# Prompt attention and sample attention in one stage, with one order of steps for every engine

### Which function is being tuned?

```python
def dsa_block(q, qi, wi, q_pos, k_all, v_all, ki_all, key_pos, n_sel):
    ...
    _, sel = lax.top_k(score, n_sel)
    valid = jnp.take(key_pos, sel) <= q_pos[None, :, None]
    ...
    s = jnp.einsum('bqhd,bqkhd->bhqk', q, kg, preferred_element_type=f32) * (HEAD_DIM_ATT ** -0.5)
    s = jnp.where(valid[:, None], s, -jnp.inf)
    p = jax.nn.softmax(s, axis=-1)
    o = jnp.einsum('bhqk,bqkhd->bqhd', p.astype(vg.dtype), vg, preferred_element_type=f32)
    return o.astype(q.dtype)
...
    k_past = cache_k[l][page_table].reshape(bs, past, N_HEADS_ATT, HEAD_DIM_ATT)
    v_past = cache_v[l][page_table].reshape(bs, past, N_HEADS_ATT, HEAD_DIM_ATT)
```

### Which lines change?

Both stages become one. `attention_order()` lists the steps of each with a weight, and merges the two lists so that both advance by the same share; TensorE, ScalarE, VectorE and the queue of key loads all follow the merged order. PSUM and SBUF are divided: prompt scores get two banks of 512 columns (before: four), transposed probabilities two banks shared with the row of reciprocals and the output (before: three and one), transposed keys and transposed weights share two banks (before: four and one), and sample scores have one bank in chunks of 256 keys (before: two in chunks of 512). There is one buffer of transposed probabilities (before two) and one of sample scores (before two). A page unit is 2 pages instead of 4, in rings of 4 as before. Queries of the prompt are read one tile at a time. From tile 4 on, the maximum of a prompt item is taken in two parts and joined.

```diff
         self.lengths_at = self.words - 5800
-        self.kv_at = self.z_at + 2 * SEQ
...
+HALF_KEYS = 2 * PAGE
+
+
+def attention_order():
+
+
+    items = [(t, hp) for t in range(NT) for hp in range(H // 2)]
+    chunks = lambda n: range(-(-(items[n][0] + 1) * P // 512))
+    prompt, sample = [], []
+
+    def scores(n):
+        return [(("score", n, c), 0.56 * min(512, (items[n][0] + 1) * P - 512 * c) / 512) for c in chunks(n)]
+
+    for n in range(2):
+        prompt += scores(n) + [(("exp", n, 0), 0.0)]
+    for n, (t, hp) in enumerate(items):
+        coming = scores(n + 2) if n + 2 < len(items) else []
+        prompt.append((("turn", n, 0), 0.22 * (t + 1)))
+        prompt += coming[0:1]
+        prompt.append((("row", n, 0), 0.2))
+        prompt.append((("value", n, 0), 0.22 * (t + 1)))
+        prompt += coming[1:]
+        if coming:
+            prompt.append((("exp", n + 2, 0), 0.0))
+    NH = PAST // HALF_KEYS
+    IT = DB // 2
+    keys = lambda i: [(("s_keys", 2 * i + b2, 0), 0.9) for b2 in range(2)] if i < IT * NH else []
+    weights = lambda it: [(("s_turn", it, g), 0.45) for g in range(NPG // 4 + 1)]
+    sample += [(("s_prep", 0, 0), 1.0)] + keys(0)
+    for it in range(IT):
+        for c in range(NH):
+            sample += keys(it * NH + c + 1) + [(("s_score", it, c), 1.1)]
+            if it:
+                sample.append((("s_value", it - 1, c), 1.0))
+        if it:
+            sample += [(("s_value", it - 1, NH), 0.3), (("s_scale", it - 1, 0), 1.0), (("s_out", it - 1, 0), 0.3)]
+        sample += [(("s_score", it, NH), 0.5), (("s_max", it, 0), 3.0), (("s_exp", it, 0), 3.0)] + weights(it)
+    for c in range(NH + 1):
+        sample.append((("s_value", IT - 1, c), 1.0))
+    sample += [(("s_scale", IT - 1, 0), 1.0), (("s_out", IT - 1, 0), 0.3)]
+    total = [sum(w for _, w in x) for x in (prompt, sample)]
+    order, at, done = [], [0, 0], [0.0, 0.0]
+    lists = prompt, sample
+    while at[0] < len(prompt) or at[1] < len(sample):
+        i = min((i for i in range(2) if at[i] < len(lists[i])), key=lambda i: done[i] / total[i])
+        step, w = lists[i][at[i]]
+        order.append(step)
+        at[i] += 1
+        done[i] += w
+    return items, order
...
+    prob = [k.view(m.take(2 * SEQ), 2, SEQ) for _ in range(2)]
+    kp = [k.view(m.take(2 * AW), 2, AW) for _ in range(KV_RING)]
+    vp = [k.view(m.take(2 * AW), 2, AW) for _ in range(KV_RING)]
+    kts = [k.view(m.take(4 * HALF_KEYS), 4, HALF_KEYS) for _ in range(KV_RING)]
+    probT = k.view(m.take(2 * SEQ), 2, SEQ)
...
+    score_banks, turn_banks, s_banks = (0, 1), (2, 3), (4, 5)
+    s_scores, values_out, row_out = k.psum[6][:, 0:HALF_KEYS], k.psum[turn_banks[0]][:, 0:P], k.psum[turn_banks[1]][:, 0:P]
+    s_out = k.psum[7][:, 0:2 * P]
+    parts = [(2 * P, 4 * P), (4 * P, SEQ)]
+    part_of = lambda t: 0 if t < 4 else 1
...
+            for u in range(2):
+                load_pages(sp, u, a["cache_k"], kp, k_landed)
+            for t in (2, 3):
+                load_queries(t)
+            load_part(0)
+            for u in range(2, KV_RING):
+                load_pages(sp, u, a["cache_k"], kp, k_landed)
+            load_part(1)
+            for kind, x, y in order:
+                if kind == "s_keys" and x + KV_RING < 2 * IT * NH:
+                    sp.wait_ge(s_turned_a, uses_a[kind, x, y] + 1)
+                    sp.wait_ge(s_turned_v, uses_v[kind, x, y] + 1)
+                    load_pages(sp, x + KV_RING, a["cache_k"], kp, k_landed)
+                if kind == "score" and x >= EARLY_ITEMS:
+                    t, hp = items[x]
+                    if hp == H // 2 - 1 and y == len(widths(t)) - 1 and t + 2 < NT:
+                        sp.wait_ge(scores, score_no[x, y] + 1)
+                        load_queries(t + 2)
 
...
+            pool.wait_ge(made, EARLY_ITEMS)
+            for u in range(KV_RING):
+                load_pages(pool, u, a["cache_v"], vp, v_landed)
+            for i in range(IT * NH - 2):
+                pool.wait_ge(v_used, i + 1)
+                for u in (2 * i + KV_RING, 2 * i + KV_RING + 1):
+                    load_pages(pool, u, a["cache_v"], vp, v_landed)
 
...
+            def score(n, c):
...
+                if score_no[n, c]:
+                    pe.wait_ge(maxed, 2 * score_no[n, c])
+                for i in range(2):
+                    rows = slice(i * HD, (i + 1) * HD)
+                    last = pe.matmul(k.psum[score_banks[i]][:, 0:w], qs[rows], ks[rows, hp, c * 512:c * 512 + w], start=True, stop=True)
                 last.then_inc(scores, 1)
 
             def turn(n):
                 t, hp = items[n]
                 pe.wait_ge(exped, 2 * (n + 1))
-                for i in range(2):
-                    for g in range((t + 4) // 4):
-                        at = place[(n, i, g)]
-                        if at >= 3:
-                            pe.wait_ge(kept_v if groups[at - 3][1] == 0 else kept_a, nth[at - 3])
-                        for j in columns(t, g):
-                            last = pe.transpose(k.psum[bank_of(at)][:, (j % 4) * P:(j % 4 + 1) * P], prob[n % 2][:, i, j * P:(j + 1) * P], k.c["ident"])
+                for g, w in enumerate(widths(t)):
+                    for i in range(2):
+                        if g:
+                            pe.wait_ge((kept_v, kept_a)[i], before(n) + g)
+                        elif n:
+                            pe.wait_ge((out, row_kept)[i], n)
+                        for j in range(w // P):
+                            at = g * 512 + j * P
+                            last = pe.transpose(k.psum[turn_banks[i]][:, j * P:(j + 1) * P], prob[n % 2][:, i, at:at + P], k.c["ident"])
                         last.then_inc(turned, 1)
+            def row(n):
                 pe.wait_ge(widened, n + 1)
+                pe.transpose(row_out, wide[n % 2], k.c["ident"]).then_inc(row_turned, 1)
...
+            def s_keys(u):
+                pe.wait_ge(k_landed[u % KV_RING], 32 * (u // KV_RING + 1))
+                for half in range(2):
+                    n = (uses_v if half else uses_a)["s_keys", u, 0]
+                    if n:
+                        pe.wait_ge(s_kept_v if half else s_kept_a, n)
+                    elif half:
+                        pe.wait_ge(prep, 2 * H + 1)
+                    for i in range(4):
+                        p, j = 2 * half + i // 2, i % 2
+                        last = pe.transpose(k.psum[s_banks[half]][:, i * PAGE:(i + 1) * PAGE], kp[u % KV_RING][:, j, p * P:(p + 1) * P], k.c["ident"])
+                    last.then_inc(s_turned_v if half else s_turned_a, 1)
+
+            def s_score(it, c):
+                n = it * (NH + 1) + c
+                if n:
+                    pe.wait_ge(copied, n)
+                else:
+                    pe.wait_ge(prep, 2 * H + 1)
+                at, w = c * HALF_KEYS, HALF_KEYS if c < NH else NS
+                pe.matmul(s_scores[:, 0:w], k.b["sel_at"][0:NS, it * P:(it + 1) * P], k.maskS[0:NS, at:at + w], start=True, stop=False,
+                          skip_group_check=True)
+                u = 2 * (it * NH + c)
+                if c < NH:
+                    kept = after["s_keys", u + 1, 0]
+                    pe.wait_ge(s_kept_a, kept[0])
+                    pe.wait_ge(s_kept_v, kept[1])
...
+            def s_turn(it, g):
+                if g == 0:
+                    pe.wait_ge(s_exped, it + 1)
+                n = (uses_v if g % 2 else uses_a)["s_turn", it, g]
+                pe.wait_ge(s_kept_v if g % 2 else s_kept_a, n)
+                for j in range(4 * g, min(4 * g + 4, NPG + 1)):
+                    w = PAGE if j < NPG else NS
+                    last = pe.transpose(k.psum[s_banks[g % 2]][0:w, (j % 4) * P:(j % 4 + 1) * P], S[:, j * P:j * P + w], k.c["ident"])
+                last.then_inc(s_turned_v if g % 2 else s_turned_a, 1)
+
...
+            for kind, x, y in order:
+                if kind == "score":
+                    score(x, y)
+                if kind == "turn":
+                    turn(x)
...
+            def maxes(n, c):
...
+                no = score_no[n, c]
+                dve.wait_ge(scores, no + 1)
+                if n >= 2 and c == 0:
+                    dve.wait_ge(turned, 2 * group_end[n - 2])
                 for i in range(2):
-                    dve.tensor_tensor_reduce(out=prob[n % 2][:, i, 0:w], in0=k.banks[:, i * 1024:i * 1024 + w], in1=mask[:, 0:w], scale=1.0,
-                                             scalar=NEG_SCORE, op0=ALU.add, op1=ALU.max, accum_out=top[:, n, i:i + 1]).then_inc(maxed, 1)
-                dve.wait_ge(maxed, 2 * (n + 1))
-                dve.tensor_scalar(low[:, n, :], top[:, n, :], -1.0, None, ALU.mult).then_inc(lowered, 1)
+                    dve.tensor_tensor_reduce(out=prob[n % 2][:, i, c * 512:c * 512 + w], in0=k.psum[score_banks[i]][:, 0:w],
```

(276 more changed lines are left out.)

345 lines of the change are left out of this document (46 added, 299 removed).

### What did one profiled run look like?

One profiled execution on the slowest core, in us unless ns is written; L12 is line 12 of the kernel. 1 busy time (PEld: TensorE's weight loads), 2 busy tenths in 40 slices (PEclk: granted clock), 3 DMA queues, 4 the chain that ended last, 5 costly groups with the idle time before them and its releaser, 6 DMA issues. The chain is left out here.

```text
span 2053.3 us, 34867 instructions
## 1 busy us (share of the span) xinstructions
PE 1840.0 (90%) x13377; PEld 1591.3 (77%) x13377; DVE 1193.1 (58%) x2344; ACT 682.1 (33%) x1376; POOL 280.4 (14%) x317
## 2 busy tenths in 40 slices
PE   5999999986588986998786699999999999999997
PEld 5888899986267874566564587999999999999996
DVE  4275488999956546765342367455445544555546
ACT  5332247653523322553332244212112212111113
POOL 5414323211511002001133100000000000000000
PEclk8999999999689986999998799999999999999998
DMA  6224322111010004403899651211111111111102
GB/s 154 74 67 121 96 81 73 31 42 50 13 43 2 3 2 144 170 1 104 264 386 365 219 167 42 82 42 42 42 41 52 42 42 48 66 42 42 42 31 87
DMA packets 121985, 177.43 MB, mean 86 GB/s; under 512 B 33256, under 2 KB 73833, under 8 KB 121692
## 3 DMA queue, kind: packets, MB, share of 16 engines
q1 hardware_dynamic: 104476, 118.05, 17.7%
q0 software_dynamic: 17344, 57.16, 8.8%
HBM read 156.64 MB, written 18.01 MB: 85 GB/s over the span
## 5 line engine op out<-in xcount | busy, mean ns | idle before, releaser
L2609 PE MATMUL banks<-front_h_hi,front_w_hi 128*128 128x364 f32 (+2 forms) x744 | 256.7, 345 | 23.8 <-POOL front_w_lo L635 10.3
L2609 PE MATMUL banks<-h_hi,ml_up_hi 128*128 128x364 f32 (+1 forms) x768 | 253.7, 330 | 1.8 <-DVE h_lo L2800 1.8
L2610 PE MATMUL banks<-h_lo,ml_up_hi 128*128 128x364 f32 (+1 forms) x768 | 253.3, 330 | 0.0
L2611 PE MATMUL banks<-h_hi,ml_up_lo 128*128 128x364 f32 (+1 forms) x768 | 253.2, 330 | 0.0
L3037 DVE TENSOR_TENSOR x<-x,banks 128x512 f32<-128x512 f32 x256 | 175.7, 686 | 126.2 <-PE banks L2611 126.0
L2610 PE MATMUL banks<-front_h_lo,front_w_hi 128*128 128x364 f32 (+2 forms) x744 | 249.0, 335 | 0.0
L2611 PE MATMUL banks<-front_h_hi,front_w_lo 128*128 128x364 f32 (+2 forms) x744 | 248.6, 334 | 0.0
L2609 PE MATMUL banks<-ml_down_hi,ml_hid_hi 128*128 128x512 f32 x512 | 199.9, 390 | 2.5 <-DVE ml_hid_lo L3015 2.5
L2610 PE MATMUL banks<-ml_down_lo,ml_hid_hi 128*128 128x512 f32 x512 | 200.0, 391 | 0.0
L2611 PE MATMUL banks<-ml_down_hi,ml_hid_lo 128*128 128x512 f32 x512 | 199.9, 390 | 0.0
L299 DVE TENSOR_SCALAR_CACHE_REDUCE work<-arena,work 128x384 bf16<-128x384 f32 (+5 forms) x194 | 176.1, 957 | 1.0 <-issue 0.3
(11 more groups left out here) (457 smaller groups left out, 3332.6 us busy)
## 6 DMA issues: line engine op xcount, KB each, us to landing
upper<-in_cache_k SPq DMA_DIRECT2D x128, 256.0 KB, 6.2
upper<-in_cache_v POOLq DMA_DIRECT2D x112, 256.0 KB, 5.8
arena<-in_w_up SPq DMA_DIRECT2D x32, 512.0 KB, 4.2
arena<-in_w_down SPq DMA_DIRECT2D x32, 512.0 KB, 5.6
work<-in_w_in POOLq DMA_DIRECT2D x30, 512.0 KB, 4.6
op_raw<-in_w_out SPq DMA_DIRECT2D x24, 512.0 KB, 3.7
arena<-in_x_prompt SPq DMA_DIRECT2D x8, 512.0 KB, 5.2
upper<-in_cache_v SPq DMA_DIRECT2D x16, 256.0 KB, 5.2
```

The source lines that it names most:

```text
L2609: pe.matmul(out, lh, rh, start=start, stop=False)
L2610: pe.matmul(out, lh, rl, start=False, stop=False)
L2611: return pe.matmul(out, ll, rh, start=False, stop=stop)
```

### How long did it take before?

| | |
|---|---|
| time, median of 3 runs | 2053.21 us (2050.49 to 2056.37) |
| the profiled execution: time, span | 2055.06 us, 2053.3 us |
| busy TensorE (matmul) | 1840.0 us, 90% |
| busy VectorE | 1193.1 us, 58% |
| busy ScalarE | 682.1 us, 33% |
| granted TensorE clock, mean of the span | 0.945 |
| bytes moved by DMA | 177.43 MB |

### What did the forecast say?

TensorE was taken to run almost without a gap in the prompt part and often stand waiting in the sample part. Sum: 2053 - 39.7 - 4 + 11, about 2020 us, between 1988 and 2052; faster 0.79, same 0.08, slower 0.13.

### What happened to the run time?

The edit cost 3.7% of the run time.

The changed kernel took 2128.35 us (median of 4 runs, 2124.59 to 2136.87), the one before 2054.04 us beside it. The ratio is 1.0369, with a 95% interval of 1.0334 to 1.0404: it is slower by 3.7%.

The account below looks back on a forecast made before the run.

Parts of the forecast that it names:

- The waits of the sample part, 39.7 us: TensorE's sample-part waits for value pages 14.5, key pages 13.9, before weight transposes 7.6, key copies 3.7 us; all taken out.
- Fewer banks and buffers add 11 us: Added waits from fewer buffers: half a 690 ns copy left uncovered in each of 32 prompt items, 11 us.
- TensorE's own work stays nearly what it was: Merging both attention parts was to leave TensorE's own work nearly unchanged.
- 4 us come back from a slow stretch: Sample part, 1120 to 1140: 10.09 us of work at clock 0.61 becomes about 6 at full clock.
- The way to a slower kernel: VectorE's in-order list delays 64 key units (44 us) and four reductions (9 us): about 2073 us; slower given 0.13.

### Why was the prediction wrong?

The forecast was 2020 us, 34 less than before; the change made it 3.7% slower, 2128 us. The main cause is shown: three waits of TensorE, 90 us in all, each mended alone and then all together. With all three mended, and about 25 us of them left, the kernel took 2057.6 us, 1.0004 of the kernel before (0.9989 to 1.0019). The largest is a cost that the sum did not have at all, an order: VectorE widens the reciprocals of a prompt item only after the maxima of the item two ahead, so that TensorE waits for it in 30 of 32 items, 35.7 us in all. Before the change this step stood one item earlier. With that step moved forward alone the kernel took 2094.9 us, and the ratio fell from 1.0369 to 1.0198.

- *The waits of the sample part, 39.7 us, would be filled by prompt work.* Half of this held. The waits for key pages (13.9 us) and for the exponential (7.6 us) shrank to 2.2 and under 1 us, because prompt steps stand in their place. The waits for value pages, priced at 14.5 us, rose to 19.8. The forecast overlooked that the last iteration's values stand at the end of both lists, where almost no prompt work is left. It also overlooked that the change gives up loading the last values through the key queue. One queue then issues a page every 1.15 us into a ring two chunks deep, 4.6 us a chunk. With half of these pages put back on the key queue and into the buffers of keys, and nothing else, the waits fell to 7.0 us and the kernel took 2113.9 us: 1.0 point of ratio less, about 20 us (the medians differ by 14, but each kernel was timed beside its own kernel before). The Trainium skill says, on the page "Trainium Kernel Development and Optimization" under Key Constraints, that issuing DMAs from several engines "only saves the sequencer's issue time". The trace is in keeping with that, 4.6 us of issue to 4.5 to 5.7 us between most chunks; but the second queue came with more buffers, so this run does not show that issue time alone was the limit. Nor would the gain that was forecast have come with the waits mended: TensorE was then idle for 59.8 us of attention in place of 67.0, 7 us less, where the forecast has about 29 (39.7 less 11).

- *Fewer banks and buffers add 11 us, half a copy in each of 32 prompt items.* This term is three times too small. In the changed kernel TensorE waits 34.6 us between the two halves of the transposes. (The 35.7 us at the reciprocals come on top; they are no lack of banks, since moving the step took them away with the same banks.) The price of a copy (690 ns) was right. But a copy is not what TensorE waits for; it waits until VectorE or ScalarE has worked off what stands before that copy in its list: two maxima of 0.69 us, a copy of keys, or two exponentials of about 1 us. All 15 waits for ScalarE's copies, 19.1 us, stand behind such a pair of exponentials. With scores put between the two halves of the transposes, alone, the ratio fell by 1.0 point, to 1.0269. At the reciprocals, the timeline of one item has VectorE idle for 3.73 us while the 0.38 us of widening stands behind a step that is not ready.

- *TensorE's own work stays nearly what it was, and 4 us come back from a slow stretch.* Its busy time in attention grew instead, from 283.7 to 313.5 us. The granted clock over the stage is 0.87 where it was 0.92 and 0.90, and there are twice as many products, of 256 keys in place of 512. Over the whole span TensorE was busy for 1866.7 us in the changed kernel, for 1854.4 with the same number of instructions once the three waits were mended, and for 1840.0 before. So 12.3 us went with the waits, and 14.4 stayed. About 5 us of these are smaller pieces: the products of the samples and their masks took 43.8 us in pieces of 256 keys in that kernel, and 38.4 in pieces of 512 before, at the same granted clock (0.90). The rest was not split further.

- *The way to a slower kernel* was named as VectorE's list holding TensorE up, with 2073 us: 44 us for copies of keys that stand behind prompt work, and 9 us for four reductions. The mechanism is the right one, and the place was mostly wrong. TensorE hardly waits for copies of keys (4.1 us for ScalarE's). It waits for the prompt's own short steps, which stand behind other work in the same lists, copies of keys among it: one of them is directly in front of the widening in about a third of its waits, 11 of the 35.7 us. The reductions did hold TensorE up: one stands behind the longest of these waits (4.2 us), and two more behind the two longest for VectorE's copies (2.9 and 3.0 us).

- *Was it the merging?* No. With the divided banks and buffers and the new order inside an item, but the two lists one after the other, the kernel took 2267.8 us, 1.1032 of before. So the merging saves about 136 us (6.6 points) of the 212 that the rest of the change costs when nothing fills its waits. The late widening is a part of that cost (50.6 us of waits there), so the price of the divided banks alone is not known. The trade as a whole loses 3.7 points as made, and breaks even with the three waits mended. The Trainium skill, on the page "Perfetto Trace Analysis" under Optimization Strategy, says that stretches with different limits may gain from being interleaved. The run with the lists one after the other agrees with that as far as the merging goes.

What stays open is how much lower a merged order could come. After the three edits, the early widening, the scores between the transposes and half of the late values on the key queue, TensorE still waits 15.3 us for ScalarE's copies of probabilities, which stand behind exponentials, and 7.0 and 6.4 us for value and key pages; none of that was tried. It is also open whether the late values needed the second queue or only the added buffers.

### What carries over to other kernels?

When two stages are merged, look in each engine's list for short steps that another engine needs and that are ready early, and put them ahead of long ones that wait: 0.38 us of VectorE's work in the wrong place cost about 35 us here. Before banks and buffers are divided for an overlap, price the chain of one item with what is left of them, including the queue in front of every copy, since the overlap first has to pay that back. And look at the end of the merged order: what has no partner there runs at the pace of its loads.

### What did the runs show of the hardware?

In one run TensorE's clock stayed low for 80 us beside short gaps. With the lists one after the other, the granted clock stood at 0.50 (1.2 GHz) when the prompt part began, as it did in the kernel before. There it rose within the next 20 us (0.82 from 820 to 840 us); here it stayed at 0.50 for 80 us, and was between 0.59 and 0.93 in the stretches of 20 us that follow up to 1100. The listed waits of this prompt part are each at most 1.9 us long, the one at its start (4.8 us) apart.

```profile
800.00:820.00 20.00, 11.30 (x37) 5.71 (x37) 8.97 (x35) 4.87 (x17) 1.33 (x3) 0.50 0.67 190
820.00:840.00 20.00, 12.94 (x52) 6.37 (x52) 6.77 (x33) 6.07 (x24) 0.00 (x0) 0.50 0.70 256
840.00:860.00 20.00, 13.01 (x53) 6.81 (x53) 7.07 (x30) 5.41 (x18) 1.69 (x3) 0.50 0.07 17
860.00:880.00 20.00, 13.61 (x65) 8.42 (x65) 6.40 (x25) 5.57 (x17) 2.69 (x5) 0.50 0.34 102
```

So the loss in that run has two parts. Its prompt part lost 82 us to idle time (98.9 - 16.6) and 72 to longer matmuls (199.7 - 127.9). Most of the second part is the clock: 127.9 us at 0.92 would be about 181 us at 0.65, an estimate from these rows. What kept the clock down in it was not tested.
